# Dense down product: the weight sums of parts two to four formed ahead of the copy of the last turned activations

## The chip, the cores and the metric

The kernel runs on one core of a Trainium2 chip. A core has a matrix engine (TensorE, in the profile PE for the matmuls and PEld for the loading of their stationary operand), a vector engine (VectorE, DVE), an activation engine (ScalarE, ACT), a general engine (GpSimd, POOL), and SyncE (SP), which here issues the transfers of weights. The metric is the device time of one execution in microseconds, as the median over several runs. Each engine works through its own list of instructions in order; between engines only semaphores set the order.

## The reference, cut to what matters

The program is one layer block (attention, a recurrent mix, projections) followed by a second block of two layers. The first of these two layers ends in a dense gated feed-forward, which is where the change lies; the second ends in a mixture of eight experts.

```
# h: 256 x 1024 rows, normalised; DENSE_FF = 2816
def _swiglu(h, w_gate, w_up, w_down):
    return (jax.nn.silu(h @ w_gate) * (h @ w_up)) @ w_down

x = x + _swiglu(h, dense_w_gate[j], dense_w_up[j], dense_w_down[j])   # layer 0
...
x = x + _moe(h, moe_router[j], moe_w_gate[j], moe_w_up[j], moe_w_down[j])   # layer 1
return _rmsnorm(x, final_norm)
```

Everything is float32. The step of interest is the last product of the dense feed-forward, 256 x 2816 activations times 2816 x 1024 weights.

## The kernel before, in words

`feed_forward` (from L2509) holds the dense feed-forward. The gate and up products run over six column stretches of the 2816 hidden columns (five of 512, one of 256). The gated rows `hid` of each stretch are turned by TensorE (`turn_hid`, `turn_last_hid`) into a PSUM bank, and ScalarE and VectorE copy them into `hidT`, which holds the 22 blocks of 128 hidden columns with the 256 tokens along the free axis. The turning of the last stretch is one step of its own: `turn_last_hid` on TensorE (L2653) and its copy `turned_last` on VectorE (L2811 to L2816).

The down product is done in the seven-product form of a 2 x 2 block multiplication. The blocks on the left are the two halves of the tokens (`early`, `late`) by the two halves of the 22 hidden blocks; those on the right are the two halves of the hidden blocks by the two halves of the 1024 output columns. It is cut into six parts (`plan["down"]`): parts 0 to 4 take two hidden blocks from each half, part 5 takes one. Counted from zero, the change's "parts two to four" are 2, 3 and 4. For each part VectorE or GpSimd forms two sets of sums:

- `sum_rows(i)`, four sums r1 to r4 of the turned activations (L2828 to L2831), written to `down_rows[i]`. Parts 0 and 4 share one of these buffers, parts 1 and 3 another; part 2 uses the old `hid[0]`.
- `sum_weights(eng, i)`, four sums of the weights (L2587, L2589, L2591, L2593), each waiting for the one before. The third is written over a block of the loaded weights, the others go to `down_weights[i]`. Parts 0 and 4 share a buffer, and so do parts 1 and 5. For part 0 GpSimd forms them, for parts 1 to 5 VectorE. Before its first sum the step waits until the part's weights have landed, until all sums of the part before are done, and until the buffer is free (for parts 4 and 5 by `down_done`, which TensorE raises when parts 0, 1 and 2 are finished).

TensorE (`down`, in `part_product`, L1307 to L1315) runs part 0, part 1, then `turn_last_hid`, then part 2; in each of these the seven products follow each other. Parts 3 to 5 are taken together instead: for each of the seven products, in the order one, six, five, two, three, seven, four, it runs part 5, then 3, then 4, and then the bank is full. Product "one" needs only weights and turned activations. Products five, six, seven and four wait for a weight sum of their part, three for the last row sum: "six" of part 5 waits for the second weight sum of part 5, which is the sum on L2589. After "seven" TensorE turns the finished first rows for the next layer (`after.turn`, which shows as L1322).

The weights lie in a ring of slots in SBUF. SyncE goes through one fixed list of chunks (`load_weights`, L274 to L288) and before each waits until TensorE has given back the slot's old chunk; a down part is one chunk in two transfers (L285), other chunks are one transfer (L287). The chunks of parts 3, 4 and 5 are given back only with the first instruction of `after.turn`.

VectorE's list around the change is: the last steps of the gate and up products, then for i from 0 to 5 `sum_rows(i)` and, from part 1 on, `sum_weights(dve, i)`, with `turned_last` after part 1 (`split` is 2); then the additions of the seven products into the residual rows (L2835, L2867, L2871).

Of the kernel before, what the change touches and what calls it, by code (L numbers as in the profile page):

```python
# [2508 lines left out]
def feed_forward(core, plan, lead, after, room, spare, spare_left, low, sevens):  # L2509
# [3 lines left out]

    nc, h, uT, banks = core.nc, core.h, core.uT, core.banks
    widths = [w for _, w in FF_COLS]
    n_cols, parts = len(widths), plan["down"]
    hidT = low.take(FF // P, SEQ)
    split, grouped = 2, 3
# [13 lines left out]
    down_done, gate_raised, hid_ready = (core.new_semaphore(n) for n in ("down_done", "gate_raised", "hid_ready"))  # L2532
# [30 lines left out]
    def down_sums(i):  # L2563
        n = parts[i][2]
        return [down_rows[i][:, m * n * P:(m + 1) * n * P].rearrange("p (k t) -> p k t", t=P) for m in range(4)]

    def down_operands(i):
        _, k, n = parts[i]
        return [hidT[:, k0 + k:k0 + k + n, rows] for rows in (early, late) for k0 in (0, FF_HALF)]

    def down_blocks(i):
        chunk, _, n = parts[i]
        w = core.view(chunk)
        return [w[:, tiles, cols] for tiles in (slice(0, n), slice(n, 2 * n)) for cols in (slice(0, BANK), slice(BANK, DM))]

    def sum_weights(eng, i):
        chunk, _, n = parts[i]
        b11, b12, b21, b22 = down_blocks(i)
        one, two, four = (t[:, 0:n, :] for t in down_weights[i])
        summed = 4 * n_cols + 4 * i  # L2580
        core.wait_weights(eng, chunk)
        eng.wait_ge(*sevens.weights_summed.at(summed))
        if i < 4:
            eng.wait_ge(*banks.ready(J["first", n_cols - 2 + i // 2]))
        else:
            eng.wait_ge(down_done, i - 3)
        eng.tensor_tensor(one, b12, b11, ALU.subtract).then_inc(sevens.weights_summed.sem, 1)  # L2587
        eng.wait_ge(*sevens.weights_summed.at(summed + 1))
        eng.tensor_tensor(two, b22, one, ALU.subtract).then_inc(sevens.weights_summed.sem, 1)  # L2589
        eng.wait_ge(*sevens.weights_summed.at(summed + 2))  # L2590
        eng.tensor_tensor(b12, b22, b12, ALU.subtract).then_inc(sevens.weights_summed.sem, 1)  # L2591
        eng.wait_ge(*sevens.weights_summed.at(summed + 3))
        eng.tensor_tensor(four, b21, two, ALU.subtract).then_inc(sevens.weights_summed.sem, 1)  # L2593
        eng.wait_ge(*sevens.weights_summed.at(summed + 4))
# [178 lines left out]
    def _(dve):  # L2773
# [33 lines left out]
        def turned(c):  # L2807
            j, out, got = hid_copied(dve, c, 1)
            banks.leave(dve.tensor_copy(out, got), j)

        def turned_last():  # L2811
            c, j = n_cols - 1, J["hidT", n_cols - 1]
            dve.wait_ge(*banks.ready(j))
            out = hidT[:, 4 * c:4 * c + widths[c] // P, :]
            banks.leave(dve.tensor_copy(out, banks(j)[:, :].rearrange("p (k t) -> p k t", t=SEQ)), j)
            dve.wait_ge(*banks.left(j))  # L2816

        def sum_rows(i):
            _, k, n = parts[i]
            for c in ((FF_HALF + k + n - 1) // 4, k // 4):  # L2820
                if c < n_cols - 1:
                    for tt in range(NT):
                        dve.wait_ge(*banks.left(J["hidT", c, tt]))
            a11, a12, a21, a22 = down_operands(i)
            r1, r2, r3, r4 = down_sums(i)
            if i in (3, 4):
                dve.wait_ge(down_done, i - 2)
            step(dve.tensor_tensor(r1, a21, a22, ALU.add))  # L2828
            step(dve.tensor_tensor(r2, r1, a11, ALU.subtract))
            step(dve.tensor_tensor(r3, a11, a21, ALU.subtract))  # L2830
            dve.tensor_tensor(r4, a12, r2, ALU.subtract).then_inc(sevens.rows_summed.sem, 1)  # L2831
# [21 lines left out]
        for c in range(n_cols):  # L2853
            with_base(c)
            times_late(c)
            if c:
                turned(c - 1)
        for i in range(len(parts)):
            sum_rows(i)
            if i:  # L2860
                sum_weights(dve, i)
            if i + 1 == split:
                turned_last()
        for tt in range(NT):
            dve.wait_ge(*lead.rows[tt])
        j, got = done("one")
# [1163 lines left out]
```

## Time and profile before

| | |
|---|---|
| median of 3 runs | 1753.08 us (1751.75 to 1753.41) |
| profiled execution, first to last instruction (span) | 1752.6 us |
| TensorE busy | 1702.0 us, 97% of the span |
| VectorE busy | 506.9 us, 29% |
| ScalarE busy | 297.4 us, 17% |
| GpSimd busy | 247.1 us, 14% |
| bytes moved | 484.84 MB, mean 277 GB/s |
| mean granted TensorE clock | 0.990 of full speed |

The page gives the profiled execution by its span; the whole runs stand around it. A busy share is an average over all stages. Matmuls are pipelined and their ends are modelled, so starts are safer to subtract than ends; each float32 matmul of this kernel shows as two records, so that a product of two blocks has four and a part of seven products 28. The granted clock is given as a share of 2.4 GHz: 1.00 is the full level and 0.50 is 1.2 GHz.

### The profile page before, as it was taken

The page shows a single profiled execution, that of the slowest core. Times are in us where ns is not written, and L with a number is a line of the kernel's source. Part 1 is how long each engine was busy: PE and PEld are TensorE (multiplying, and loading weights), DVE is VectorE, ACT ScalarE, POOL GpSimd, SP SyncE. Part 2 cuts the span into 40 slices and gives each one's busy share as a digit, 9 for nine tenths or more (in the row PEclk, how much of TensorE's full clock was granted, in tenths as well). Part 3 has the DMA queues.
Part 4 walks back from the last instruction along what each step waited for, and adds up shares of the span by engine and source line. Part 5 has one row for each costly group of instructions (what it writes and reads, how often), then busy time and mean ns, then how long its engine had stood idle before and what let it go on. Part 6 is the DMA issues. An engine that isn't in the chain of part 4 may idle for free.

```text
span 1752.6 us, 25345 instructions
## 1 busy us (share of the span) xinstructions
PE 1702.0 (97%) x11012; PEld 837.2 (48%) x11012; DVE 506.9 (29%) x887; ACT 297.4 (17%) x589; POOL 247.1 (14%) x187
## 2 busy tenths in 40 slices
PE   8999999999999999899999999999999999999997
PEld 4586664455654454447554433343443334444332
DVE  3643325243655236466331100020110101102012
ACT  1210221124321010134211111020110201102011
POOL 0210000042557750037000000000000000000000
PEclk9999999999999999999989999999999999999999
DMA  9742125644233444344648999999999999999997
GB/s 333 258 145 98 49 73 181 227 136 156 97 129 131 148 176 178 129 158 149 239 157 347 420 418 426 420 423 421 380 420 419 425 421 421 422 410 393 420 420 293
DMA packets 114017, 484.84 MB, mean 277 GB/s; under 512 B 15828, under 2 KB 24421, under 8 KB 89966
## 3 DMA queue, kind: packets, MB, share of 16 engines
q1 hardware_dynamic: 106544, 466.53, 67.4%
q0 software_dynamic: 3056, 10.88, 1.7%
q10 hardware_dynamic: 4302, 5.75, 1.0%
q8 instruction: 90, 1.47, 0.3%
q14 instruction: 25, 0.20, 0.0%
HBM read 477.08 MB, written 8.15 MB: 277 GB/s over the span
## 4 chain that ended last, share of the span: by engine, by line
PE 86%; DMA 7%; DVE 4%; issue 1%; ACT 1%; SPq 0%; POOL 0%; ACTq 0%; DVEq 0%; POOLq 0%
PE bank L3303 22%; PE bank L1299 18%; PE bank L1311 13%; PE bank L3367 7%; PE bank L3319 7%; PE bank L3377 4%; DMA ring<-in_moe_w_up 3%; DMA ring<-in_moe_w_down 2%; PE bank L550 2%; PE bank L625 2%; PE bank L1322 2%; PE bank L3335 2%; PE bank L1931 1%; DMA ring<-shift_rows 1%; DMA shift_rows<-ring 1%
## 5 line engine op out<-in xcount | busy, mean ns | idle before, releaser
L3303 PE MATMUL bank<-ring,work 128*64 128x512 f32 x1400 | 396.5, 600 | 8.0 <-DMA ring<-in_moe_w_up 7.4
L1299 PE MATMUL bank<-ring,work 128*128 128x512 f32 (+3 forms) x944 | 389.0, 568 | 6.6 <-DVE work L2303 2.8
L1299 PEld LDWEIGHTS bank<-ring,work 128*128 128x128 f32 x944 | 174.6, 191 | 195.9 <-issue 173.2
L3303 PEld LDWEIGHTS bank<-ring,work 128*64 128x64 f32 x1400 | 125.1, 138 | 205.0 <-issue 203.4
L1311 PE MATMUL bank<-ring,work 128*128 128x512 f32 (+1 forms) x458 | 195.2, 580 | 7.4 <-DVE ring L2589 7.4
L3303 PE MATMUL bank<-work 128*64 128x512 f32 x392 | 172.7, 594 | 0.0
L3367 PE MATMUL bank<-ring,work 128*64 128x512 f32 x704 | 156.8, 595 | 4.8 <-DMA ring<-in_moe_w_down 4.8
L1311 PEld LDWEIGHTS bank<-ring,work 128*128 128x128 f32 x458 | 86.5, 191 | 106.4 <-issue 96.4
L3319 PE MATMUL bank<-ring,work 128*32 128x256 f32 x1736 | 125.4, 380 | 0.0
L3460 POOL DMA_DIRECT2D expert_rows<-work x7 | 3.6, 520 | 763.1 <-DVE work L3523 603.8
L3367 PEld LDWEIGHTS bank<-ring,work 128*64 128x64 f32 x704 | 49.6, 137 | 100.9 <-issue 99.9
L3504 DVE TENSOR_TENSOR work<-work,bank 32x256 f32<-32x256 f32 x70 | 29.4, 420 | 219.4 <-ACT work L3423 218.2
L3319 PEld LDWEIGHTS bank<-ring,work 128*32 128x32 f32 x1736 | 67.5, 110 | 44.8 <-issue 9.7
L3303 PEld LDWEIGHTS bank<-work 128*64 128x64 f32 x392 | 52.6, 137 | 53.3 <-issue 53.0
L3519 DVE COPY work<-bank 64x512 f32<-64x512 f32 x8 | 5.5, 693 | 240.0 <-PE bank L3367 240.0
L3496 DVE TENSOR_TENSOR work<-work,bank 64x512 f32<-64x512 f32 x56 | 38.8, 692 | 122.3 <-ACT work L3414 114.1
L1311 PE MATMUL bank<-work 128*128 128x512 f32 (+1 forms) x144 | 60.0, 562 | 0.0
L3319 PE MATMUL bank<-work 128*32 128x256 f32 x504 | 57.2, 380 | 0.0
L3414 ACT ACTIVATE work<-bank 64x512 f32<-64x512 f32 x56 | 33.0, 590 | 131.4 <-PE bank L3303 131.4
L3377 PE MATMUL bank<-ring,work 128*32 128x256 f32 x896 | 52.2, 381 | 0.0
L3423 ACT ACTIVATE work<-bank 64x256 f32<-64x256 f32 x35 | 12.1, 373 | 217.4 <-PE bank L3319 212.2
L3445 ACT COPY work<-bank 64x512 f32<-64x512 f32 x8 | 4.6, 578 | 250.4 <-PE bank L3367 250.4
(478 smaller groups left out, 1740.8 us busy)
## 6 DMA issues: line engine op xcount, KB each, us to landing
ring<-in_moe_w_down SPq DMA_DIRECT2D x43, 2048.0 KB, 18.9
ring<-in_moe_w_gate SPq DMA_DIRECT2D x26, 2048.0 KB, 21.4
ring<-in_moe_w_up SPq DMA_DIRECT2D x24, 2048.0 KB, 18.3
ring<-in_w_in SPq DMA_DIRECT2D x20, 2048.0 KB, 8.9
ring<-in_moe_w_up SPq DMA_DIRECT2D x25, 1536.0 KB, 11.5
ring<-in_moe_w_gate SPq DMA_DIRECT2D x23, 1536.0 KB, 13.5
work<-in_moe_w_down SPq DMA_DIRECT2D x12, 2048.0 KB, 17.0
work<-in_moe_w_up SPq DMA_DIRECT2D x8, 2048.0 KB, 22.7
```

The lines of the kernel that those rows point to most:

```text
L550: mm = pe.matmul(banks(j)[:, 0:SEQ], w[:, n, pair * P:(pair + 1) * P], uT[:, n, :], start=(n == 0), stop=(n == KD - 1))
L625: mm = pe.matmul(banks(j)[own, head(h)], left[own, tt, h, :], right[own, tt, h, :], start=True, stop=True)
L1299: mm = pe.matmul(banks(j)[:, 0:width], x[:, k0 + kt, tt * P:(tt + 1) * P], w[:, kt, c0:c0 + width], start=first and n == 0, stop=last and ...
L1311: mm = pe.matmul(core.banks(j)[:, 0:width], left[:, k, :], right[:, k, :], start=(first and k == 0), stop=(k == tiles - 1), skip_group_che ...
L1322: mm = pe.transpose(core.banks(j)[:, n * P:(n + 1) * P], src[:, tt, k * P:(k + 1) * P], core.ident)
L3303: mm = pe.matmul(out[rows, :], xgT[:, q * tiles + k, 0:64], w[n][:, k, cols], start=(q == 0 and k == 0), stop=last)
L3319: mm = pe.matmul(out[quarter[m], :], xgT[:, q * tiles + k, 64:96], w[m // 2][:, k, cols], start=(q == 0 and k == 0 and c % 2 == 0), stop=l ...
L3335: mm = pe.transpose(turn_out[c % 2][:, k * P:(k + 1) * P], hid[g % 4][:, k:BANK:4], ident)
L3367: mm = pe.matmul(y_wide[half, :], hidT[:, 4 * c + k, 64:128], w[:, k, n * BANK:(n + 1) * BANK], start=first, stop=last)
L3377: mm = pe.matmul(y_narrow[quarter[q], 0:256], hidT[:, 4 * c + k, 0:32], w[:, k, q * 256:(q + 1) * 256], start=first, stop=last)
L3414: nc.scalar.activation(sil[g % 2][upper, 0:BANK], wide_of(g % NC)[lower, :], ACT.Silu).then_inc(silu64, 1)
L3496: dve.tensor_tensor(hid[g % 4][upper, :], sil[g % 2][upper, 0:BANK], wide_of(g % NC)[upper, :], ALU.mult)\
```

## The change: what it does

On VectorE the fixed loop over the six parts is written out in another order. Up to the weight sums of part 1 the order is the same. Then come the row sums of part 2 and the weight sums of parts 2, 3 and 4, then the copy `turned_last`, then the row sums of parts 3, 4 and 5, then the weight sums of part 5. The wait on `down_done` ahead of the row sums of parts 3 and 4 asks for 2 and 1 (before: 1 and 2). No instruction is added or dropped; TensorE, ScalarE, GpSimd and SyncE keep their lists.

```
             if i in (3, 4):
-                dve.wait_ge(down_done, i - 2)
+                dve.wait_ge(down_done, 5 - i)
...
-        for i in range(len(parts)):
+        sum_rows(0)
+        sum_rows(1)
+        sum_weights(dve, 1)
+        sum_rows(2)
+        for i in (2, 3, 4):
+            sum_weights(dve, i)
+        turned_last()
+        for i in (3, 4, 5):
             sum_rows(i)
-            if i:
-                sum_weights(dve, i)
-            if i + 1 == split:
-                turned_last()
+        sum_weights(dve, 5)
```

## Rows read from the trace of the kernel before

**Rows 1.** Page, the chain that ended last, shares of the span by engine

```profile
PE 86%; DMA 7%; DVE 4%; issue 1%; ACT 1%; SPq 0%; POOL 0%; ACTq 0%; DVEq 0%; POOLq 0%
```

**Rows 2.** Waits, 655 to 730 us: waiter <- awaited: total us, times, longest

```profile
DVE work L2815 <- PE bank L2653: 15.5, 1, 15.5
...
PE bank L1311 <- DVE ring L2589: 7.4, 1, 7.4
```

**Rows 3.** Timeline of TensorE, 655 to 730 us: start, duration, operation, count [idle before]

```profile
656.60 24.20 PE L1311 MATMUL bank<-ring,work 128*128 128x512 f32 x56
680.64 0.60 PE L2653 MATMUL bank<-work 128*128 128x128 f32 x4
...
693.10 4.46 PE L1311 MATMUL bank<-ring,work 128*128 128x512 f32 x10
705.00 2.08 PE L1311 MATMUL bank<-ring,work 128*128 128x512 f32 x2 [7.44 <-DVE ring L2589]
...
728.25 1.04 PE L1322 MATMUL bank<-work 128*128 128x128 f32 x8
```

**Rows 4.** Timeline of VectorE, 610 to 735 us

```profile
664.62 1.23 DVE L2593 TENSOR_TENSOR ring<-ring 128x1024 f32<-128x1024 f32 x1
681.34 0.69 DVE L2815 COPY work<-bank 128x512 f32<-128x512 f32 x1 [15.50 <-PE bank L2653]
682.07 0.42 DVE L2828 TENSOR_TENSOR work<-work 128x256 f32<-128x256 f32 x1
...
683.79 1.22 DVE L2587 TENSOR_TENSOR work<-ring 128x1024 f32<-128x1024 f32 x1
...
688.83 0.43 DVE L2828 TENSOR_TENSOR work<-work 128x256 f32<-128x256 f32 x1
...
702.34 0.29 DVE L2828 TENSOR_TENSOR work<-work 128x128 f32<-128x128 f32 x1
...
704.25 0.69 DVE L2589 TENSOR_TENSOR ring<-ring 128x512 f32<-128x512 f32 x1
```

**Rows 5.** Windows, TensorE alone: length, busy (count), granted clock, DMA share, GB/s

```profile
700.00:702.00 2.00, 0.00 (x0) 0.90 0.00 0
...
706.00:708.00 2.00, 2.00 (x4) 0.50 0.00 0
```

**Rows 6.** SyncE's issues (timeline), and landing of the twelve transfers of L285

```profile
656.03 1.02 SPq L285 DMA_DIRECT2D ring<-in_dense_w_down  x2
...
669.67 0.82 SPq L285 DMA_DIRECT2D ring<-in_dense_w_down  x2
...
728.55 4.07 SPq L287 DMA_DIRECT2D ring<-in_w_in  x3
...
DMA to landing us min/median/max: 3.5/7.1/10.8
```

**Rows 7.** Timeline, 600 to 760 us: two VectorE rows, then GpSimd's around its pause

```profile
612.73 4.72 DVE L2794 SCALAR_TENSOR_TENSOR work<-ring,work 128x512 f32<-128x512 f32 x1 [0.86 <-ACT work L2730]
...
618.78 0.75 DVE L2804 SCALAR_TENSOR_TENSOR work<-ring,work 128x512 f32<-128x512 f32 x1
...
647.29 2.35 POOL L2593 TENSOR_TENSOR ring<-ring 128x1024 f32<-128x1024 f32 x1
741.97 4.51 POOL L2222 TENSOR_TENSOR work<-ring 128x2048 f32<-128x2048 f32 x1 [92.33 <-DMA ring<-in_w_in]
```

**Rows 8.** Waits of SyncE's queue, 706 to 1752 us (two of 17 rows)

```profile
SPq L3187 <- PE bank L3303: 207.9, 31, 10.1
...
SPq L2910 <- DVE work L2936: 41.2, 1, 41.2
```

**Rows 9.** Windows, all engines: length, PE, PEld, DVE, ACT, POOL, clock, DMA, GB/s

```profile
1000.00:1200.00 200.00, 195.73 (x1448) 78.46 (x1444) 20.75 (x40) 25.39 (x51) 1.12 (x2) 0.99 1.01 422
```

**Rows 10.** TensorE near 890 us: timeline row, and window as in rows 5

```profile
891.24 6.14 PE L3255 MATMUL bank<-work 128*128 128x96 f32 x32
...
892.00:894.00 2.00, 2.00 (x11) 0.50 0.03 8
```

## The prediction

> **What bounds the kernel now.** I read the shares of the chain of waits first, then the waits around the change, then the timelines of the two engines that wait for each other there, and last the windows with the granted clock.
>
> The chain that ended last is TensorE for 86% of the span; DMA has 7% and VectorE 4% [rows 1]. So the kernel is TensorE's own list plus a few places where TensorE stands still, and an edit on VectorE can pay only in such a place. The list of waits shows one in the down product: TensorE waited 7.4 us for the weight sum on L2589, the second sum of part 5, and in the same stretch VectorE itself waited 15.5 us for L2653, the turning of the last activations [rows 2]. The two belong together. VectorE ends the sums of part 1 at 664.62 + 1.23 = 665.85 us and does nothing until TensorE, after parts 0 and 1, turns the last activations at 680.64 [rows 3, 4]. From 681.34 on it works without a pause, and the second sum of part 5 ends at 704.25 + 0.69 = 704.94 [rows 4]; TensorE goes on at 705.00 [rows 3]. The idle time lies ahead of the copy, and the work that makes TensorE late lies behind it.
>
> **The stall, with its follow-up cost.** The pitch of a matmul record at full clock comes from parts 0 and 1: 56 records from 656.60 to 680.64, so 24.04 / 56 = 0.4293 us [rows 3]. Product "one" of parts 5, 3 and 4 is the row of 10 records at 693.10; the next record could start at 693.10 + 10 x 0.4293 = 697.39. It starts at 705.00: 7.61 us late. From there 50 records follow up to the turning at 728.25 (five of the six products left, 10 records each; "four" comes after it). At full pitch they need 50 x 0.4293 = 21.47 us, and they took 23.25: another 1.78 us. The windows say why: the granted clock falls to half while TensorE stands still (mean 0.90 from 700 to 702 us), and is still 0.50, the 1.2 GHz level, from 706 to 708 us, when TensorE is busy again [rows 5]. Without the stall TensorE is busy on both sides, and I take both terms as recoverable: 7.61 + 1.78 = 9.39 us.
>
> The Trainium skill, "TensorE: Matmul & The Clock Gate", section "What's actually happening", states that activity releases the throttle, and that the moment of release moves by about 500 ns from run to run, with where the work falls. By it the 1.78 us would be an estimated 1.3 to 2.3 us in other executions and the sum 8.9 to 9.9 us; the fall and rise in the windows agree with the first half, and no row here shows the spread.
>
> **The change part by part.** Nothing is added or removed, only the order on VectorE is new; it issues no transfers, and no other engine's list is touched.
>
> Durations, all at steady pitch [rows 4]: row sums of one full part 683.79 - 682.07 = 1.72 us; weight sums of one full part 688.83 - 683.79 = 5.04 us (1.26 a sum); the copy of the last turned activations 682.07 - 681.34 = 0.73 us; row sums of part 5 and its first two weight sums together, 702.34 to 704.94, 2.60 us. They account for the stretch before: 0.73 + 3 x (1.72 + 5.04) + 2.60 = 23.61 against 704.94 - 681.34 = 23.60.
>
> The new order from 664.62 + 1.26 = 665.88 us:
> - row sums of part 2: to 667.60. They need turned activations of earlier stretches only.
> - weight sums of parts 2, 3 and 4: 3 x 5.04 = 15.12, to 682.72. These 16.84 us lie in VectorE's old idle time of 15.5 us, so they cost TensorE nothing; the cover is TensorE's parts 0 and 1 up to 680.64 and part 2 behind them.
> - the copy: TensorE's turning is long done, so it starts at 682.72 instead of 681.34, 1.4 us late, and ends the step at 683.45. The first that need it are products of parts 3 to 5 behind "six", and all of these come after 697.39.
> - row sums of parts 3 and 4: 3.44, to 686.89.
> - row sums of part 5 and its second weight sum: 2.60, to 689.49. TensorE wants it at 697.39, so 7.90 us are to spare. What is next late is nothing in this stage.
>
> Waits that VectorE meets on the new way. The weights of part 4 were issued last among those moved forward, by 656.03 + 1.02 us, and those of part 5 by 669.67 + 0.82; the longest landing of the twelve was 10.8 us [rows 6], so they are in by 667.9 and 681.3, while their sums start at 677.7 and about 688. The sums of part 4 also need part 0 finished on TensorE: half of 24.04 us after 656.60, 668.6, again ahead of 677.7. The changed numbers on `down_done` ask for parts 0 and 1, finished before the turning at 680.64 that the copy waits for anyway; I cost them at nothing, and if that cover were gone, they could hold VectorE only to that same 680.64. Part 2 on TensorE finds its sums at 672.6 us, earlier than before. Behind each moved wait only VectorE's own list is queued, and its next customers are the additions of product "one", full at 697.39.
>
> Bounds: for the sums in their new place the lower end is the measured 1.26 us each, as they are the same instructions on the same buffers; the upper end is one beside a reading GpSimd, priced below. I take 1.26, since GpSimd is idle from 649.64 to 741.97 [rows 7]. For what follows the down product, the gain is between 0 (somebody later waits for something that did not move) and 9.39. I take 9.39: SyncE issues in one list; the three chunks at 728.55, with the turning, are its next issues behind the stall [rows 6], and from there it waits for TensorE, save for the last outputs, for which it waits for VectorE (15 and 2 of 17 rows of its waits) [rows 8]. So all transfers move with TensorE.
>
> Sum: span 1752.6 - 9.4 = 1743.2 us. The median of the runs lies 0.5 us above that span, so 1753.08 - 9.39 = 1743.7 us.
>
> **The rivals.**
> 1. The clock falls elsewhere. All later work moves forward by 9.4 us, and near 890 us TensorE runs 32 matmuls in 6.14 us at 0.50 clock [rows 10]. If the fall missed them, they would take some 3.07 us and the gain would be 12.5: 1740.6 us. If the low stretch reached as far over the following dense matmuls, it would cost the same: 1746.8 us. For it: such stretches start and end around small waits. Against: the pattern of work there is the same, merely earlier.
> 2. The expert stage keeps its end. From 1000 to 1200 us the DMA engines are full at 422 GB/s [rows 9]. If the transfers could not start earlier, TensorE would wait for them and give back all: 1753.1 us. Against it: the start of each transfer is released by TensorE [rows 8], so a full queue moves as a whole. The same time comes out if a wait that I overlooked holds the moved sums to the old 681 us.
> 3. The other side: the twelve moved weight sums stretch. VectorE's L2794 took 4.72 us at 612.73, beside GpSimd, where L2804 on the same shape took 0.75 at 618.78 [rows 7]; 3.97 us more. The second sum of part 5 may slip 7.90 us before TensorE notices, and 704.94 - 689.49 = 15.45 us before it is later than now. So from the fourth stretched sum on (4 x 3.97 = 15.9) the change is slower; all twelve would give 47.6 - 15.5 = 32 us more, 1785 us. Against it: GpSimd does nothing in that stretch [rows 7]. The Trainium skill, "SBUF — State Buffer", section "Who interferes with whom", states that a VectorE instruction with two SBUF inputs, as each of these sums is, contends with a GpSimd instruction that reads SBUF. The row at 612.73 agrees with it.
>
> **How the numbers follow.** The forecast, within a microsecond or so of 1743.7, has 0.80. Rival 1 has 0.05 for 1740.6 and 0.07 for 1746.8, rival 2 has 0.05, rival 3 has 0.03. The range 1741.0 to 1747.0 takes the forecast with its spread of runs (1.7 us here) and rival 1's lossy side; it leaves out about 0.13. About 0.2%, 3.5 us, is what a measurement of this kernel can tell from no change: faster by more 0.92 (forecast and both sides of rival 1), within 0.05, slower 0.03.
>
> **What would show it.** In the changed trace VectorE's 15.5 us pause before L2815 is gone; sixteen sums run from about 665.9 to 682.7; the copy starts near 682.7; the second sum of part 5 ends near 689.5; TensorE has no idle time from 656 to its turning; the turning is at 718.9 instead of 728.25; the clock is 1.00 from 690 to 720; the next three chunks are issued near 719.2, and every later stage is 9.4 us earlier. It is wrong if TensorE still waits for a sum of parts 2 to 5, if VectorE pauses ahead of a moved sum, or if the turning is early and the end is not.

## The result and the profile after

The changed kernel took 1739.49 us (median of 4 runs, 1738.84 to 1742.29) beside 1752.41 us for the kernel before: a ratio of 0.9934, 95% interval 0.9922 to 0.9947. The forecast was 1743.7 us, with a range from 1741.0 to 1747.0. The direction was right and the time fell by more than forecast, below the range. Later runs, told below, bring the two closer: over 21 runs, these four included, the changed kernel has a median of 1741.1 us, and 46 later runs of the unchanged kernel have one of 1751.0 us (84 more, timed beside the experiments, 1751.2 us).

The page of the changed kernel: the span, and the shares of the chain that ended last (VectorE had 4% in [rows 1]).

```profile
span 1737.0 us, 25346 instructions
...
PE 89%; DMA 6%; DVE 2%; ACT 1%; issue 1%; SPq 0%; ACTq 0%; DVEq 0%
```

The timeline of VectorE answers to [rows 4], with start, duration, line and shape, and in brackets the idle time ahead.

```profile
660.28 1.23 DVE L2593 TENSOR_TENSOR ring<-ring 128x1024 f32<-128x1024 f32 x1
...
663.27 1.22 DVE L2587 TENSOR_TENSOR work<-ring 128x1024 f32<-128x1024 f32 x1
...
668.47 1.23 DVE L2587 TENSOR_TENSOR work<-ring 128x1024 f32<-128x1024 f32 x1 [0.20 <-DVE work L2593]
...
677.45 1.23 DVE L2593 TENSOR_TENSOR ring<-ring 128x1024 f32<-128x1024 f32 x1
678.71 0.69 DVE L2815 COPY work<-bank 128x512 f32<-128x512 f32 x1
...
684.78 0.69 DVE L2589 TENSOR_TENSOR ring<-ring 128x512 f32<-128x512 f32 x1
...
693.36 0.69 DVE L2871 COPY ring<-bank 128x512 f32<-128x512 f32 x1 [6.43 <-PE bank L1311]
```

The 15.5 us of idle time ahead of L2815 are gone, and the second sum of part 5 (L2589 at 684.78) ends long before TensorE asks for it. VectorE's pause has moved behind the sums, where it waits for product "one" (6.43 us) and nobody waits for it. TensorE, as in [rows 3]:

```profile
676.30 0.60 PE L2653 MATMUL bank<-work 128*128 128x128 f32 x4
...
688.77 5.31 PE L1311 MATMUL bank<-ring,work 128*128 128x512 f32 x12
693.92 1.88 PE L1311 MATMUL bank<-work 128*128 128x512 f32 x4
...
714.53 1.04 PE L1322 MATMUL bank<-work 128*128 128x128 f32 x8
```

The row of 10 records has become one of 12 without a bracket: "six" follows "one" without a wait. Between the two turnings (below: the seam) lie 714.53 - 676.30 = 38.23 us, against 728.25 - 680.64 = 47.61 in [rows 3]: 9.38 us less, with 9.39 forecast. That the two agree so closely is no test of the restart term, since both are taken from the same execution before. The windows that answer to [rows 5], with length, busy time and count, granted clock, DMA share, GB/s:

```profile
692.00:698.00 6.00, 6.00 (x15) 1.00 0.54 195
698.00:704.00 6.00, 6.00 (x15) 1.00 0.00 0
```

The two spans differ by 15.6 us, however, and the seam is 9.4 of them. The two kernels run the same 11012 matmul records in the same order, so each record of one can be set against its fellow. Ahead of the change, where the kernels are alike, the changed one was already 4.3 us earlier (676.30 against 680.64). Of this 0.9 us arose before 90 us, and 3.5 us near 173 us. The windows of that place, first the kernel before, then the changed one:

```profile
170.00:175.00 5.00, 3.47 (x64) 0.75 0.18 67
175.00:180.00 5.00, 5.00 (x12) 0.56 0.00 0
```

```profile
170.00:175.00 5.00, 4.62 (x71) 1.00 0.03 11
175.00:180.00 5.00, 5.00 (x13) 1.00 0.00 0
```

The profiled execution before had a stretch of half clock here, and the changed kernel's had none: by the trace's records of the granted clock it was at half from 172.5 to 179.4 us. The remaining 1.9 us arose behind the seam.

### The profile page after: what moved, and what is told of

It is laid out like the page before. It is cut to its first block, busy times and chain, and to the rows that moved or that the text cites. A ratio compares the mean times of both kernels' runs of the same rounds, so it can differ in the third digit from the quotient of the medians.

```text
span 1737.0 us, 25346 instructions
## 1 busy us (share of the span) xinstructions
PE 1694.6 (98%) x11012; PEld 832.4 (48%) x11012; DVE 506.9 (29%) x887; ACT 297.3 (17%) x589; POOL 247.3 (14%) x187
## 4 chain that ended last, share of the span: by engine, by line
PE 89%; DMA 6%; DVE 2%; ACT 1%; issue 1%; SPq 0%; ACTq 0%; DVEq 0%
PE bank L3307 22%; PE bank L1299 20%; PE bank L1311 14%; PE bank L3371 8%; PE bank L3323 7%; PE bank L3381 4%; DMA work<-in_moe_w_up 2%; DMA ring<-in_moe_w_up 2%; DMA ring<-in_moe_w_down 2%; PE bank L550 2%; PE bank L3339 2%; PE bank L625 2%; PE bank L1322 2%; DMA ring<-in_w_in 1%; PE bank L1931 1%
## 6 DMA issues: line engine op xcount, KB each, us to landing
ring<-in_moe_w_up SPq DMA_DIRECT2D x25, 1536.0 KB, 10.7
```

## The experiments

Theory A: the change is worth the seam alone, and what the whole time showed beyond it is low-clock stretches that come and go in either kernel. Theory B: the later stages become faster for good because all of them start earlier. Theory C: the old stall shifted the router stage (near 890 us in the kernel before) into a longer stretch of low clock, and its end takes that away.

**The changed kernel again, and the kernel before against itself.** No edit.

> The changed kernel, run again. From the turning of the last activations (L2653) to the turning for the next layer (L1322): 38.2 us in every execution, against 47.6 before. Theory A (the change is worth those 9.4 us; what the whole time showed beyond them is half-clock stretches that come and go near 173, 890 and in the expert stage, in either kernel): the ratio over more rounds moves toward 0.9946, and the profile shows a half-clock stretch near 173 us in some executions of this kernel too. Theory B (the later stages are faster for good because all starts 9.4 us earlier): the ratio stays near 0.9934 and the stretch from the turning for the next layer to the end is again about 1.9 us shorter than before.

> The kernel before, unchanged, profiled again and timed against itself. Ratio 1.000. Theory A: the half-clock stretch at 173 to 178 us, worth 4.3 us in the first profile, is missing in some executions, so that spans of one and the same kernel differ by 4 us; the stretch from 728.25 to the end (1024.3 us) varies by 1 to 2 us as well. Theory B: it does not vary, and the low clock near 173 us is there again.

The changed kernel: 1739.17 us, ratio 0.9939 (0.9926 to 0.9952), seam 38.23 us. The kernel before: 1750.96 us, ratio 1.0002, no low clock near 173 us, span 1748.9 instead of 1752.6 us. Its seam is longer than in the first profile:

```profile
688.59 4.45 PE L1311 MATMUL bank<-ring,work 128*128 128x512 f32 x10
700.48 2.08 PE L1311 MATMUL bank<-ring,work 128*128 128x512 f32 x2 [7.44 <-DVE ring L2589]
702.35 3.29 PE L1311 MATMUL bank<-work 128*128 128x512 f32 x4
...
724.36 1.04 PE L1322 MATMUL bank<-work 128*128 128x128 f32 x8
```

The wait is again 7.44 us, but from 700.48 to the turning TensorE needs 23.88 us for its 50 records, 2.4 above the 21.47 at full clock. The first profile had 1.78. Four records took 3.29 us here, where the full pitch is 0.43 each: by the records of the granted clock it stayed at half until 4.71 us after "six" began, against 3.43 us in the first profile.

**Only part 2 ahead of the copy.** In the changed kernel:

```
-        for i in (2, 3, 4):
-            sum_weights(dve, i)
+        sum_weights(dve, 2)
         turned_last()
         for i in (3, 4, 5):
             sum_rows(i)
-        sum_weights(dve, 5)
+            sum_weights(dve, i)
```

> Only the row and weight sums of part 2 go ahead of the copy; parts 3 and 4 stay behind it. VectorE then ends the second sum of part 5 at 682.07 + 2 x 6.76 + 2.60 = 698.19, 0.80 us after TensorE wants it. If the slow restart belongs to the long stall only: from turning to turning 38.2 + 0.8 = 39.0 us, a gain of 8.6. If any stall there lowers the clock: 40.8 us, a gain of 6.8.

Measured 1740.28 us, ratio 0.9939 (0.9926 to 0.9952); seam 39.17 us. TensorE's timeline:

```profile
689.20 4.46 PE L1311 MATMUL bank<-ring,work 128*128 128x512 f32 x10
694.34 1.12 PE L1311 MATMUL bank<-ring,work 128*128 128x512 f32 x2 [0.68 <-DVE ring L2589]
695.30 1.88 PE L1311 MATMUL bank<-work 128*128 128x512 f32 x4
...
715.90 1.04 PE L1322 MATMUL bank<-work 128*128 128x128 f32 x8
```

A wait of 0.68 us is left, about as the sum of durations had it (0.85 from the end of the pitch to the next start, with 0.80 expected), and the records behind it run at full pitch (50 in 21.56 us, 694.34 to 715.90). So the restart cost belongs to the long stall. One of the three moved parts brings nine tenths of the gain in the seam; the timed runs do not tell this kernel from the changed one.

**The stall kept, but filled.** In the kernel before:

```
+            if name == "six":
+                j = J["hidT", n_cols - 1]
+                pe.wait_ge(*banks.left(j))
+                for _ in range(4):
+                    part_product(core, pe, j, down_operands(last[0])[0], down_blocks(last[0])[0])
             for i in (last[-1], *last[:-1]):
```

> The kernel before, in the old order; ahead of product six TensorE runs eight extra matmuls (16 records, 6.87 us) into the free bank of the turned activations, whose result nobody uses. The wait for the sum stays, so product six starts when it did. If the 1.78 us after the stall come from the lowered clock: they go, from turning to turning 45.8 us instead of 47.6, a gain of 1.8. If they come from something else (semaphores, weight loads after a wait): 47.6 us, no gain.

Measured 1747.38 us, ratio 0.9977 (0.9969 to 0.9986). TensorE's timeline, and then a window behind the restart:

```profile
688.43 11.32 PE L1311 MATMUL bank<-ring,work 128*128 128x512 f32 x26
700.33 1.12 PE L1311 MATMUL bank<-ring,work 128*128 128x512 f32 x2 [0.58 <-DVE ring L2589]
...
721.90 1.04 PE L1322 MATMUL bank<-work 128*128 128x128 f32 x8
```

```profile
702.00:708.00 6.00, 6.00 (x15) 1.00 0.00 0
```

"Six" starts as late as ever, 24.4 us behind the first turning, yet the 50 records take 21.57 us and the clock stays at 1.00. The seam is 45.94 us: 1.7 to 3.0 less than with an empty stall. The restart cost is therefore the clock's, shown by taking away the idleness and not the wait. The whole time fell by more than the seam: by about 4 us (2.5 to 5.4 by the interval), where the seam lost 2.3 on the mean of the profiles before; the rest is not accounted for.

**Extra matmuls ahead of the turning**, to shift all that follows; their results are not used. One, three and (in the kernel before) two:

```
             if name == "seven":
+                j = J["hidT", n_cols - 1]
+                pe.wait_ge(*banks.left(j))
+                for _ in range(1):   # 3; 2 in the kernel before
+                    part_product(core, pe, j, down_operands(last[-1])[0], down_blocks(last[-1])[0])
                 for i in last:
```

> The changed kernel with one extra matmul (2 records, 0.86 us) between product seven and the turning for the next layer; its result is not used. Seam to seam 38.23 + 0.86 = 39.1 us. What is asked is the stretch from the turning for the next layer to the end: 1022.5 and 1023.1 us in two profiles of the changed kernel, 1024.4 and 1024.6 in two of the kernel before. Theory A (that difference is chance): 1022 to 1025, unrelated to the added time. Theory C (it hangs on where the router's small matmuls fall against the steps of the clock, and the old stall had shifted that; the low stretch there was 10.2 us in the kernel before, 6.8 in the changed one): with 0.86 us it stays 6.8 us, from there to the end 1022.5 to 1023, whole time 0.9 us above the changed kernel, ratio 0.9942.

> The same with three extra matmuls (6 records, 2.58 us). Seam to seam 40.8 us. Theory A: from the turning to the end 1022 to 1025, whole time 2.6 us above the changed kernel, about 1742. Theory C: the router's low stretch is 10.2 us again, from the turning to the end 1024.4, whole time 4.5 us above the changed kernel, about 1743.7, ratio 0.996.

> The kernel before, in the old order and with its stall, with two extra matmuls (4 records, 1.72 us) between product seven and the turning for the next layer. Seam to seam 47.6 to 48.3 plus 1.7. Theory A: whole time 1.7 us above the kernel before, ratio 1.001. Theory C: the router's low stretch falls back to 6.8 us, from the turning to the end 1022.5, and the whole time is that of the kernel before, ratio 1.000.

> The changed kernel with three extra matmuls ahead of the turning, again; its first profile had a low stretch near 80 us that no other profile has, and was the fastest of its runs. Theory C: without that stretch, the router's low stretch is 10.2 us here and from the turning to the end 1024 to 1025 us, as in the kernel before; ratio 0.9965. Theory A: 1021 to 1024 us.

One: 1741.47 us, ratio 0.9941 (0.9927 to 0.9954), seam 39.08, low stretch 6.8 us; but 1024.0 us from the turning to the end, more than theory C gave. Three: 1744.42 us, ratio 0.9965 (0.9951 to 0.9978), seam 40.80, low stretch 6.8 us, 1020.8 us to the end (and another low stretch of 3.4 us near 81 us, ahead of all this); again: 1742.88 us, ratio 0.9954 (0.9941 to 0.9967), low stretch 10.2 us, 1022.0 us. Two in the kernel before: 1751.22 us, ratio 0.9999 (0.9990 to 1.0008), seam 49.55 (1.7 of it added), low stretch 6.8 us, 1021.6 us. The last came out as theory C had it, the others only in part: from the turning to the end everything from 1020.8 to 1024.0 us occurred, whatever the low stretch. These runs don't separate A and C.

**GpSimd at work beside the moved sums.** In the changed kernel, on GpSimd:

```
         sum_weights(pool, 0)
+        step = core.pool_steps(pool)
+        pool.wait_ge(hid_ready, 2 * n_cols)
+        for _ in range(14):
+            step(pool.tensor_tensor(both, plain, plain, ALU.add))
```

> The changed kernel with 14 extra additions on GpSimd, 128 x 512 each, both operands from SBUF, started when the last gated rows are there (about 652 us) and thus beside the moved sums; their result is not used. Rival 3 of the prediction, that the moved sums stretch beside a GpSimd that reads SBUF: the sums take some 1 to 2.4 us longer each while it works, VectorE ends the second sum of part 5 up to 17 us later than the 685.5 us of the changed kernel, TensorE waits up to 9 us, and the gain is gone. If they do not hinder each other: from turning to turning 38.2 us, time as the changed kernel.

Measured 1743.23 us, ratio 0.9952 (0.9936 to 0.9967), seam 38.90 us. Timelines of VectorE, GpSimd and TensorE:

```profile
654.53 1.15 DVE L2833 TENSOR_TENSOR work<-work 128x256 f32<-128x256 f32 x1
...
664.77 1.95 DVE L2589 TENSOR_TENSOR ring<-ring 128x1024 f32<-128x1024 f32 x1
...
675.12 1.23 DVE L2589 TENSOR_TENSOR work<-ring,work 128x1024 f32<-128x1024 f32 x1
...
653.18 19.57 POOL L2774 TENSOR_TENSOR ring<-ring 128x512 f32<-128x512 f32 x14 [7.37 <-DVE work L2808]
...
658.09 20.87 PE L1311 MATMUL bank<-ring,work 128*128 128x512 f32 x48 [1.73 <-DVE work L2835]
...
696.13 1.12 PE L1311 MATMUL bank<-ring,work 128*128 128x512 f32 x2 [0.41 <-DVE ring L2589]
```

While GpSimd works, until 672.75, a row sum takes 1.15 us instead of 0.43 and a weight sum 1.95 instead of 1.23: 0.72 us more, whatever its length. GpSimd's 14 additions stretch 14 sums, and take 1.10 us each beside row sums and 1.90 beside weight sums: the two engines' instructions follow each other in turn. VectorE comes 8.1 us later to the second sum of part 5, counted from the turning (696.07 - 678.80 = 17.27 against 685.47 - 676.30 = 9.17), the slack is used up and 0.41 us of waiting appear. Another 1.73 us appear in part 0, which waits for its row sums. So rival 3's mechanism exists, at 0.7 us a sum beside additions of 128 x 512. The row with 3.97 us lay beside an addition of 128 x 2048 (4.51 us on GpSimd), and no run puts the moved sums beside one of that size. The Trainium skill, "SBUF — State Buffer", section "Who interferes with whom", states that a VectorE instruction with two SBUF inputs contends with a GpSimd instruction that reads SBUF; the stretched sums agree.

**The kernel before, a third time.**

> The kernel before, a third profile. Theory C: the router's low stretch is again 10.2 us, and from the turning for the next layer to the end it is 1024 to 1025 us. Theory A: it is as often 6.8 us, with 1021 to 1024 us to the end. Ratio 1.000.

Measured 1750.78 us, ratio 1.0004 (0.9995 to 1.0013). Seam 48.95 us: the restart cost 3.1 us. The router's low stretch was 6.8 us and 1022.4 us followed the turning, against theory C as it was put. The next two views show the router stage of this execution and then that of the second profile of the same kernel, by TensorE's ranks product L3255 and the experts' first product L3303:

```profile
887.05 5.67 PE L3255 MATMUL bank<-work 128*128 128x96 f32 x32
893.38 3.65 PE L3303 MATMUL bank<-ring,work 128*64 128x512 f32 x16 [0.65 <-DVE work L3486]
```

```profile
886.77 6.73 PE L3255 MATMUL bank<-work 128*128 128x96 f32 x32
894.15 3.65 PE L3303 MATMUL bank<-ring,work 128*64 128x512 f32 x16 [0.65 <-DVE work L3486]
```

From the turning for the next layer (725.14 and 724.36) to the experts these are 168.2 and 169.8 us.

**Extra matmuls in the router stage**, two ahead of the second half of its small matmuls and two ahead of the ranks, in the changed kernel and in the one before; their results are not used:

```
+            if tt:
+                keep_busy(banks(J[tt]))   # two matmuls of 128 x 512
             for k in range(KD):
...
         pe.wait_ge(chosen_ready, 1)
+        keep_busy(firsts)
```

> The changed kernel with four extra matmuls (8 records of 0.43 us at full clock) in the router stage, two ahead of the second half of its small matmuls and two ahead of the ranks, so that TensorE has less light work there; the results are not used. Cost at full clock 3.4 us less about 0.4 of idle time; what the low stretch there costs comes off that, if it goes. Theory C: with the router's low stretch gone, or of one length, in this kernel and in the next one, the two differ by the seam alone, 9.4 to 10.0 us. Theory A says the same of the profile, but then the difference of the two medians should be near 12, as it is without the extra matmuls.

> The kernel before with the same four extra matmuls in the router stage. Theory C: 9.4 to 10.0 us above the run above, whatever the extra matmuls cost. Theory B (later stages faster for another reason than the router's low stretch): 12 us above it.

Changed: 1743.27 us, ratio 0.9958 (0.9945 to 0.9971). Before: 1751.25 us, ratio 1.0003 (0.9993 to 1.0013). They differ by 8.0 us, by the ratios 0.0045, some 8 us with an uncertainty of about 3. The seams differ by 9.8 (38.22 and 48.00). This speaks against the 12 us of theory B, but the runs of the first scatter widely (1738.9 to 1746.0).

**Two more profiles of each.** No edit.

> The changed kernel, a third profile and five more timed runs. Seam to seam 38.2 us. If the old stall had shifted the router's low stretch to its long form (theory C), that stretch is 6.8 us here as in both profiles so far, and the router stage ends 168.8 us after the turning. If its form is chance in either order (theory A), it is 10.2 us in some of the further profiles, with 169.8. Ratio 0.9936.

> The kernel before, a fourth profile. Seam to seam 47.6 to 49.0 us, by the length of low clock after the stall. The router's low stretch was 10.2 us in two of three profiles; theory C wants it mostly long, theory A wants no difference from the changed kernel. No low stretch near 173 us, or only now and then: the first profile is then not a typical execution. Ratio 1.000.

> The changed kernel, a fourth profile. Theory C: the router's low stretch is 6.8 us and the router stage ends 168.8 us after the turning. Theory A: either form. Ratio 0.9936.

> The kernel before, a fifth profile. Theory C: the router's low stretch is 10.2 us, with 169.8 us from the turning to the end of the router stage. Theory A: either form. Ratio 1.000.

Changed: 1741.28 us, ratio 0.9949 (0.9937 to 0.9961), and 1741.81 us, 0.9947 (0.9936 to 0.9959). Before: 1750.94 us, 0.9999, and 1751.27 us, 1.0003. All profiles of the two kernels, in us; the low stretch is read from the trace's records of the granted clock, "restart" is the seam less 38.22 and the 7.61 of idle time:

| | seam | restart | router's low stretch | turning to experts | experts to end | span |
|---|---|---|---|---|---|---|
| before, first | 47.61 | 1.78 | 10.2 | 169.8 | 854.6 | 1752.6 |
| before, second | 48.25 | 2.42 | 10.2 | 169.8 | 854.8 | 1748.9 |
| before, third | 48.95 | 3.12 | 6.8 | 168.2 | 854.1 | 1747.5 |
| before, fourth | 48.38 | 2.55 | 10.2 | 169.8 | 855.3 | 1748.7 |
| before, fifth | 48.15 | 2.32 | 10.2 | 169.8 | 856.7 | 1752.7 |
| changed, first | 38.22 | 0 | 6.8 | 168.7 | 853.8 | 1737.0 |
| changed, second | 38.23 | 0 | 6.8 | 168.8 | 854.3 | 1737.4 |
| changed, third | 38.22 | 0 | 6.8 | 168.8 | 854.4 | 1738.8 |
| changed, fourth | 38.22 | 0 | 10.2 | 169.8 | 855.8 | 1740.7 |

The restart term is half of the low clock that is left when "six" begins: by the same records, in the order of the table, 3.43, 4.71, 6.09, 4.98 and 4.52 us of it, for 1.78, 2.42, 3.12, 2.55 and 2.32 us. That is what half speed costs, and it accounts for the whole spread of the seam before. Ahead of the seam, the first turning lies at 680.64 us in the first profile and at 675.2 to 678.1 us in the eight others.

Both lengths of the router's low stretch occur in both kernels, so theory C in its strict form falls. The long form is dearer by 1.0 to 1.6 us at the experts. In all 16 profiles without extra work in the router, the length goes with the place where the clock falls: 157.7 to 158.6 us after the turning it is 10.2 us, 159.0 to 160.5 us after it, 6.8 us. The long form came in 4 of 5 and in 1 of 4; whether the old stall favours it is not settled by so few. The low stretch near 173 us occurred in the first profile alone of all. So what is shown of theory A is the seam, 9.4 to 10.7 us; of what lies beyond it, each piece varies from execution to execution in both kernels, and a part of a microsecond or two that stays could not be told from this.

## Why the prediction was right or wrong, point by point

- **The stall and its cause: right.** The idle 7.61 us were the late sum of part 5 behind the copy. They are gone, VectorE's pause is gone, no other wait took their place, and the seam fell by 9.38 us against the profile from which 9.39 was forecast.
- **The new order on VectorE: right but for a small step.** The moved sums were priced at 5.04 us a part, which is the pitch with row sums in between. Where weight sums of one part follow those of another directly, a part takes 5.20 us (663.27 to 668.47), with an idle 0.20 us in front. The copy started 2.4 us after the turning instead of 2.1, and the second sum of part 5 ended 9.2 us after it instead of 8.9. The slack of 7.90 us hid this.
- **The restart term: mis-sized.** It was taken as 1.78 us from one execution. In five profiles it is 1.8 to 3.1 us, mean 2.44, as the clock rises sooner or later after the stall. That is 0.66 us of gain not forecast: the mean seam is 48.27 us, and the change takes 10.05 off it. By the 500 ns that the Trainium skill, "TensorE: Matmul & The Clock Gate", section "What's actually happening", states for the moment of release, the prediction estimated 1.3 to 2.3 us. That counted half a microsecond of half clock as half a microsecond lost; it costs half of that here, so the estimate from the page should have been 1.5 to 2.0, and the measured terms spread further than either.
- **The base: the step that failed most.** The gain was taken off a median of three runs, 1753.08 us, and the text set the profiled span only 0.5 us below it. A run of the changed kernel that was both timed and profiled had 1738.84 us for a span of 1737.0, so 1.8 us lie around a span; the profiled execution before was one of the longer ones, with the 3.5 us near 173 us that no other profile has. The 46 later runs of the unchanged kernel have a median of 1750.97 us: 2.11 us below the base (the 84 others: 1.86 us). With this and the restart term the forecast would have been 1743.7 - 2.11 - 0.66 = 1740.9 us, and 21 runs of the changed kernel have a median of 1741.08. So the step that failed is the base, with the restart term behind it. The four runs of the result lay another 1.6 us lower, and why is not shown: with the five of the next run of the same kernel they have a median of 1739.2 us, the last twelve, on another chip than those five, one of 1741.5, while the kernel before had medians of 1750.8 to 1751.3 us on both. The interval of the result, 0.9922 to 0.9947, holds the ratio of the later medians, 0.9944.
- **The range: too narrow on its lower side**, because it took the spread of the base from three runs, 1.7 us; the 46 runs reach from 1748.6 to 1755.5 us. Rival 1, the clock falling elsewhere, had a part in this: the router stage does vary by 1.0 to 1.6 us with its low stretch, less than the 3.07 us that the rival was given.
- **Rival 2: not seen.** The expert stage did not keep its end; it took 853.8 to 855.8 us in the changed kernel and 854.1 to 856.7 before, and moved as a whole.
- **Rival 3: real, not present.** GpSimd was idle beside the moved sums; with GpSimd put there it appears, at 0.7 us a sum beside small additions.

Two things stay open: whether the router's long low stretch, about a microsecond, is more frequent behind the old stall, and why the first runs of the changed kernel were faster than its later ones.

## What to carry to other kernels

Where one engine waits for a copy and its consumer later waits for work queued behind that copy, put the work that does not need the copy in front of it; count what fits, since one part of three was almost enough here. The 7.4 us stall on TensorE cost its idle time plus a restart at half clock, 1.8 to 3.1 us here, and waits of 0.4 to 0.7 us in the same place carried no such cost. Before a gain is taken off a base, look at what the profiled execution holds that other executions may not, above all stretches of low clock far from the change, and give the base a spread from more than three runs.

## What the runs showed of the hardware that was not expected

The same 7.6 us stall cost 1.8 to 3.1 us at the restart in different executions of the same kernel, as 3.4 to 6.1 us of half clock were left when work came back. VectorE's two-operand sums beside GpSimd additions of 128 x 512 took 0.72 us more, short or long (0.43 to 1.15 us, 1.23 to 1.95 us). The router's low clock lasted 6.8 or 10.2 us, by where it began; eight extra matmul records put there in the changed kernel cost nothing visible in its profile, which was also the fastest of its runs. The clock then stayed at full and the ranks product took 3.81 us instead of the 6.22 of the first changed profile:

```profile
875.35 1.98 PE L2964 MATMUL bank<-work 128*128 128x512 f32 x4 [0.79 <-DVE work L3030]
...
878.53 3.81 PE L3266 MATMUL bank<-work 128*128 128x96 f32 x32 [0.40 <-DVE work L3037]
```

The experts then began 168.6 us after the turning, as without them; in the kernel before the same extra matmuls left a short low stretch, and they made neither kernel faster.
